# Expert products that need no gates, moved between the query products of a hybrid trunk layer

### Which function is being tuned?

```python
q = (x @ w_q).reshape(n, PEER_HEADS, 2, PEER_HALF)            # 8 heads, 2 halves of 128
s = einsum('nhpd,hpkd->nhpk', q, sub_keys)                    # 128 keys per half
top_s, top_i = top_k(s, 16)
cand_s = top_s[:, :, 0, :, None] + top_s[:, :, 1, None, :]    # 256 candidates per head
best_s, pos = top_k(cand_s, 16)
idx = take_along_axis(cand_i, pos, axis=-1)                   # one of 16384 experts
gate = softmax(best_s, axis=-1)
hid = gelu(einsum('td,thkd->thk', xb, u_tab[ib]))
out = einsum('thk,thkd->td', hid * gb, v_tab[ib])
```

### Which lines change?

The order of the 24 products and 8 score steps is written out in one list (q a query product, p an expert product, s the scores of a head). The scores of head 0 follow the second query product; later ones have three or two products between them; one expert product stands ahead of each of the scores of heads 2, 4, 5 and 7, and four behind the last. The weight stream on the host is put in the same order; TensorE's loop over the heads and those of ScalarE and SyncE become straight code. ScalarE's exponential of the gates stands ahead of the evacuation of the last two expert products, as it did.

```diff
--- before.py
+++ after.py
@@ -50,6 +50,13 @@
 PLAIN = KEPT - NTB
 BLOCKS = (0, 128, 256, 384, T - 128)
 NBL = len(BLOCKS)
+
+QUERY_ORDER = ("q q s q q q s q p s q q q s q p s q q p s q q q s q p s" + " p" * 4).split()
+F_STEPS = []
+for _step in QUERY_ORDER:
+    F_STEPS.append((_step, sum(1 for kind, _n in F_STEPS if kind == _step)))
+F_PRODUCTS = [step for step in F_STEPS if step[0] != "s"]
+assert len(F_PRODUCTS) == KD + PLAIN and F_STEPS[-1] == ("p", PLAIN - 1)
 
 Y_PARTS = ((0, 4), (4, 8), (8, 12), (12, 14), (14, KD))
 
@@ -474,14 +481,11 @@
         peel(sp, KD // 2, x_again)
 
         sp.dma_start(keys[:, :, :], keys_in).then_inc(S["keys_in"], 16)
-        with loop(sp, 0, KD // 2) as i:
-            loads(HPF + 2 * i, 4)
-
-
-        for k in range(PLAIN):
-            loads(HPG + k, 2)
-            sp.wait_ge(S[f"evacuated{k % 2}"], EV_G[k % 2] + k // 2 + 1)
-            sp.dma_start(hid_d[k, :, :], gl[k % 2][:, :]).then_inc(S[f"hid_kept{k % 2}"], 16)
+        for j, (kind, k) in enumerate(F_PRODUCTS):
+            loads(HPF + j, 2)
+            if kind == "p":
+                sp.wait_ge(S[f"evacuated{j % 2}"], EV_F[j % 2] + j // 2 + 1)
+                sp.dma_start(hid_d[k, :, :], gl[k % 2][:, :]).then_inc(S[f"hid_kept{k % 2}"], 16)
         with loop(sp, 0, NTB // 2) as i:
             for u in range(2):
                 loads(HPG + PLAIN + 2 * i + u, 2)
@@ -786,29 +790,25 @@
         norm(1)
 
 
-        def queries(h):
-            for u in range(2):
-                if not isinstance(h, int):
-                    act.wait_ge(S["score_ps"], h)
-                act.wait_ge(S["piece_used"], P_F + 4 * h + 2 * u + 2)
-                act.activation(halves(qh[u][:, :]), both(u), ACT.Copy).then_inc(S[f"evacuated{u}"], 1)
-
-        peel(act, H, queries)
-
-        def plain(k):
+        def query(n, j):
+            h, u = divmod(n, 2)
+            if h:
+                act.wait_ge(S["score_ps"], h)
+            act.wait_ge(S["piece_used"], P_F + 2 * j + 2)
+            act.activation(halves(qh[u][:, :]), both(j % 2), ACT.Copy).then_inc(S[f"evacuated{j % 2}"], 1)
+
+        def plain(k, j):
 
             if k >= 2:
                 act.wait_ge(S[f"hid_kept{k % 2}"], 16 * (k // 2))
-            act.wait_ge(S["piece_used"], P_G + 2 * k + 2)
-            act.activation(halves(gl[k % 2][:, :]), both(k % 2), ACT.Gelu).then_inc(S[f"evacuated{k % 2}"], 1)
-
-        for k in range(PLAIN - 2):
-            plain(k)
-
-        act.wait_ge(S["shifted"], H)
-        act.activation(gate[:, :, :, :], gate[:, :, :, :], ACT.Exp).then_inc(S["gate_exp"], 1)
-        for k in range(PLAIN - 2, PLAIN):
-            plain(k)
+            act.wait_ge(S["piece_used"], P_F + 2 * j + 2)
+            act.activation(halves(gl[k % 2][:, :]), both(j % 2), ACT.Gelu).then_inc(S[f"evacuated{j % 2}"], 1)
+
+        for j, (kind, n) in enumerate(F_PRODUCTS):
+            if (kind, n) == ("p", PLAIN - 2):
+                act.wait_ge(S["shifted"], H)
+                act.activation(gate[:, :, :, :], gate[:, :, :, :], ACT.Exp).then_inc(S["gate_exp"], 1)
+            (query if kind == "q" else plain)(n, j)
         act.wait_ge(S["pickT_ps"], 1)
         flat = aux[:, :, :].rearrange("p a b -> p (a b)")
         for x in range(3):
@@ -1652,11 +1652,14 @@
         peel(pe, KD // 2, e)
         norm_sum(1, KD - 1, 1, stop=True)
 
-        def scores(h, first=False):
-            for u in range(2):
-                pe.wait_ge(S[f"evacuated{u}"], EV_F[u] + h + 1)
-            if not first:
+        def scores(h):
+            for u in range(2):
+                j = F_PRODUCTS.index(("q", 2 * h + u))
+                pe.wait_ge(S[f"evacuated{j % 2}"], EV_F[j % 2] + j // 2 + 1)
+            if h:
                 pe.wait_ge(S["scores_read"], h)
+            else:
+                pe.wait_ge(S["keys_in"], 16)
             for b, t0 in enumerate(BLOCKS):
                 for u in range(2):
                     c = (b % 2) * 256 + u * NK
@@ -1664,17 +1667,13 @@
                                      start=True, stop=True)
             last.then_inc(S["score_ps"], 1)
 
-        product(HPF, 0, 0, EV_F[0], xh, xl, 2, chunk_ready(1))
-        product(HPF + 1, 0, 1, EV_F[1], xh, xl, 2)
-        pe.wait_ge(S["keys_in"], 16)
-        product(HPF + 2, 0, 0, EV_F[0] + 1, xh, xl, 2)
-        scores(0, True)
-        product(HPF + 3, 0, 1, EV_F[1] + 1, xh, xl, 2)
-        with loop(pe, 2, H) as h:
-            product(HPF + 2 * h, 0, 0, EV_F[0] + h, xh, xl, 2)
-            scores(h - 1)
-            product(HPF + 2 * h + 1, 0, 1, EV_F[1] + h, xh, xl, 2)
-
+        j = 0
+        for kind, n in F_STEPS:
+            if kind == "s":
+                scores(n)
+            else:
+                product(HPF + j, 0, j % 2, EV_F[j % 2] + j // 2, xh, xl, 2, None if j else chunk_ready(1))
+                j += 1
 
         def turn():
             pe.wait_ge(S["pick_done"], 1)
@@ -1709,10 +1708,6 @@
                           between=lambda t: unit(6 * c + AFTER.index(t)) if t in AFTER else None)
                     unit(6 * c + 5)
 
-        product(HPG, 0, 0, EV_G[0], xh, xl, 2)
-        scores(H - 1)
-        for k in range(1, PLAIN):
-            product(HPG + k, 0, k % 2, EV_G[k % 2] + k // 2, xh, xl, 2)
         turn()
         pe.wait_ge(S["pickT_done"], 1)
         peel(pe, NTB // 2, gmats)
@@ -1815,13 +1810,16 @@
                                   pieces(f["w_br_sc"][0]).reshape(KD, 1, 128, 1024)], axis=1
                                  ).reshape(-1, 128, 1024))
     stream += [pieces(z_w), pieces(gdn_w), pieces(f["w_br_dn"][0])]
-    stream += [pieces(f["w_o"][0]), pieces(f["peer_wq"][0])]
+    stream += [pieces(f["w_o"][0])]
+    wq = pieces(f["peer_wq"][0]).reshape(KD, 2, 128, 1024)
 
     u = f["peer_u"][0].reshape(NK, NG, G2, 2, NPIECE, 128).transpose(1, 2, 3, 5, 4, 0).reshape(NG, 2 * G2, 128, 1024)
 
     v = f["peer_v"][0].reshape(NK, NG, G2, KD // 2, 2, 128).transpose(1, 3, 0, 4, 2, 5).reshape(
         NG, KD // 2, 128, 1024)
-    stream += [u[g] for g in range(1, EARLY)] + [u[0]] + [v[g] for g in range(EARLY - 1)]
+    early = np.concatenate([u[g] for g in range(1, EARLY)], axis=0)
+    stream += [(wq if kind == "q" else early.reshape(KEPT, 2, 128, 1024))[n] for kind, n in F_PRODUCTS]
+    stream += [early[2 * PLAIN:], u[0]] + [v[g] for g in range(EARLY - 1)]
     for g in range(EARLY - 1, NG - 1):
         stream += [u[g + 1], v[g]]
     stream.append(v[NG - 1])
```

### Where does the old version spend its time?

One profiled execution on the slowest core, in us unless ns is written; L12 is line 12 of the kernel. 1 busy time (PEld: TensorE's weight loads), 2 busy tenths in 40 slices (PEclk: granted clock), 3 DMA queues, 4 the chain that ended last, 5 costly groups with the idle time before them and its releaser, 6 DMA issues.

```text
span 5970.3 us, 104856 instructions
## 1 busy us (share of the span) xinstructions
PE 5698.3 (95%) x42614; PEld 5611.7 (94%) x42614; DVE 2183.2 (37%) x3873; ACT 594.4 (10%) x971; POOL 2798.3 (47%) x1576
## 2 busy tenths in 40 slices
PE   8999999999999987988899999999999999999998
PEld 7998888999999977978899999999999999999997
DVE  7933232221242069788533222222222222222223
ACT  3310000100110010122100000000000000000000
POOL 3443333333455434422355555555555555555553
PEclk9999998999999988999999999999999999999999
DMA  2331111222334221234433222222222222222222
GB/s 101 94 97 57 60 61 61 70 66 79 109 119 146 99 69 59 80 125 150 156 129 108 93 96 92 93 98 90 101 90 98 93 98 90 101 90 90 100 91 82
DMA packets 229423, 563.98 MB, mean 94 GB/s; under 512 B 53520, under 2 KB 102928, under 8 KB 224016
## 3 DMA queue, kind: packets, MB, share of 16 engines
q1 hardware_dynamic: 229136, 559.46, 28.0%
HBM read 488.65 MB, written 70.74 MB: 94 GB/s over the span
## 4 chain that ended last, share of the span: by engine, by line
PE 86%; DVE 5%; issue 3%; ACT 1%; DVEq 1%; DMA 0%; POOL 0%; SPq 0%; ACTq 0%; POOLq 0%
PE ps L1434 78%; PE aux L1541 4%; PE aux L1701 2%; DVE ob L1345 1%; PE aux L1609 1%; PE aux L1453 1%; PE aux L1608 1%; DVE oa L1343 0%; DVE ti L1270 0%; DVE sel L1314 0%; DVE mrall L1271 0%; ACT pp L706 0%; PE aux L1553 0%; DVE ti L1278 0%; DVE tv L1267 0%
## 5 line engine op out<-in xcount | busy, mean ns | idle before, releaser
L1434 PE MATMUL ps<-xh,wh 128*128 128x288 f32 x7968 | 2414.2, 303 | 35.5 <-DVE xl L918 33.3
L1434 PE MATMUL ps<-xl,wh 128*128 128x288 f32 x7968 | 2374.6, 298 | 2.1 <-issue 2.1
L1434 PE MATMUL ps<-xh,wl 128*128 128x288 f32 x7968 | 2365.4, 297 | 0.0
L555 POOL CAST wh<-wr 128x1024 fp32r<-128x1024 f32 x786 | 830.0, 1056 | 3067.1 <-PE ps L1434 1712.4
L557 POOL TENSOR_TENSOR wl<-wr,wh 128x1024 fp32r<-128x1024 f32 x786 | 1968.2, 2504 | 63.0
L1434 PEld LDWEIGHTS ps<-xh,wh 128*128 128x128 f32 x7968 | 1517.5, 190 | 49.8 <-issue 30.8
L1434 PEld LDWEIGHTS ps<-xl,wh 128*128 128x128 f32 x7968 | 1520.8, 191 | 4.3 <-issue 2.4
L1434 PEld LDWEIGHTS ps<-xh,wl 128*128 128x128 f32 x7968 | 1523.3, 191 | 0.0
L1434 PE MATMUL ps<-yh,wh 128*128 128x288 f32 x4608 | 1373.2, 298 | 9.3 <-DVE yl L1364 4.7
L1434 PE MATMUL ps<-yl,wh 128*128 128x288 f32 x4608 | 1365.1, 296 | 0.0
L1434 PE MATMUL ps<-yh,wl 128*128 128x288 f32 x4608 | 1360.4, 295 | 0.0
(11 more groups left out here) (222 smaller groups left out, 2717.7 us busy)
## 6 DMA issues: line engine op xcount, KB each, us to landing
wr<-in_w SPq DMA_DIRECT2D x786, 512.0 KB, 3.3
gates_s<-gbuf SPq DMA_DIRECT2D x12, 3072.0 KB, 11.9
gtile<-gates_s SPq DMA_DIRECT2D x32, 1152.0 KB, 6.0
qkv<-qkv_s SPq DMA_DIRECT2D x9, 768.0 KB, 6.0
hid_s<-gl SPq DMA_DIRECT2D x20, 288.0 KB, 11.7
gl<-hid_s SPq DMA_DIRECT2D x20, 288.0 KB, 4.1
mg<-in_x SPq DMA_DIRECT2D x4, 1152.0 KB, 9.6
qkv_s<-lo SPq DMA_DIRECT2D x16, 288.0 KB, 3.0
```

The lines of the kernel that those rows point to most:

```text
L555: pool.tensor_copy(wh[u][:, :, :], wr[u][:, :, :]).then_inc(S["hi_done"], 1)
L1434: mm_ = pe.matmul(ps[slot][:, half, 0:HT], a[w][:, t, :], b[:, k, cols], start=first and t == tiles_[0] and x == 0, stop=last and t == til ...
```

### How fast was the old version?

| | |
|---|---|
| time, median of 3 | 5968.07 us (5967.83 to 5975.09) |
| profiled execution | 5972.14 us, span 5970.3 us |
| granted TensorE clock, mean share of full speed | 0.968 |
| TensorE busy | 5698.3 us (95%) |
| VectorE busy | 2183.2 us (37%) |
| GpSimd busy | 2798.3 us (47%) |
| ScalarE busy | 594.4 us (10%) |
| a ScalarE evacuation of 128x576 | 652 ns |

### What was expected?

VectorE's top-16 chain was to replace TensorE's seven products behind the last scores as what ends last. Transposes 29 us earlier, less 2 for the clock, plus 1 to 2 for shorter heads: about 28 us, so 5940 us, between 5932 and 5949.

### What happened to the run time?

Faster: a run takes 0.51% less time than it did.

| | before | after |
|---|---|---|
| time, median | 5971.58 us (4 runs) | 5940.77 us (4 runs, 5934.53 to 5942.5) |
| ratio, 95% interval | | 0.9949 [0.9934, 0.9964] |
| profiled execution: span | 5970.3 us | 5939.5 us |
| mean granted TensorE clock | 0.968 | 0.969 |
| TensorE busy | 5698.3 us | 5695.8 us |

The kernel became 30.8 us faster, by the medians and by the two spans alike. TensorE's busy time hardly changed (2.5 us less); what went is waiting.

What follows compares the result with a forecast made beforehand.

Steps and rivals of the forecast that it cites:

- the wait for head 1: VectorE at head 1: must wait for three products, 2.5 us lost, starting at 2209.5 us instead of 2218.49.
- The waits at the scores nearly vanish: TensorE at the scores: five waits, 44.8 us in all, nearly vanish; it reaches head 7 at 249 us, VectorE admits at 252.
- A new wait at the transposes: TensorE ahead of the transposes: idle about 20 us, as only four products (51.2 us) stand behind the last scores.
- VectorE becomes the chain that ends last: End of the query part: VectorE's gates, ready at 2492.5 us, set the transposes, 29 us earlier than before.
- VectorE starts earlier: Head 0: scores one product earlier, at about 2166 us instead of 2177.65; VectorE starts at 2168.5.
- Head lengths: VectorE's heads: head 1 to head 7 keep 241.8 us; some longer heads may shorten, 2 us gained.
- The clock gives back 2 us: TensorE at the transposes: clock at the lower level for a few microseconds after the wait, 2 us given back.
- The rival with the other outcome: VectorE's heads: denser GpSimd splits stretch each by 4 us, eating the whole gain, about 5971 us; chance of same time 0.04.

### Why was the prediction right?

The main cause, as measured: the query part ends when VectorE has completed its top-16 chain over eight heads and TensorE has done what stands behind the last scores, and the change shortened both. Before, VectorE had its gates at 2501.4 us, but seven expert products (89.6 us) stood behind the last scores, and the transposes waited for TensorE until 2521.31. With four behind them, VectorE's chain became the last one. With the scores of head 0 one product earlier, that chain also began 10.6 us sooner (first maxima at 2169.83 instead of 2180.44). The transposes started at 2488.74 us, 32.6 us earlier, and 1.8 us of that was given back behind them. The kernel went from 5971.58 to 5940.77 us. The mechanism was as forecast; one step of the forecast, the wait for head 1, did not happen, and its number came right by luck.

- *The waits at the scores nearly vanish.* They fell from 44.8 us in five to 4.7 us in one. The forecast was that TensorE reaches head 7 about 3 us before VectorE admits it, 249 against 252 us behind the first scores. Measured from there it was 246.2 against 250.9. The 249 was a slip of the sum: eighteen products of 12.8 us and seven score steps of 2.25 us are 246. With only the old order put back in the new code all five waits returned (44.6 us) and the time was 5969.62 us, so the order makes the difference and not the straight code.
- *A new wait at the transposes, because only four products are left behind the last scores.* Forecast about 20 us, measured 14.6. The gates were ready at 2488.7 us instead of the forecast 2492.5.
- *VectorE becomes the chain that ends last.* Shown by adding work to it: 10.8 us of needless additions behind the last head moved the transposes by 10.8 us against the first maxima, and the kernel took 5952.51 us.
- *VectorE starts earlier.* Forecast 2168.5 us for head 0, measured 2169.83. With the scores of head 0 moved alone the kernel took 5961.53 us, 0.14% less than before. With these scores at their old place and the expert products between the scores kept, it took 5951.84 us, 0.36% less. Together that is 0.50% against the 0.51% of the whole, well within their intervals.
- *Head 1 must wait for three products, 2.5 us lost. This did not happen.* Forecast start 2209.5 us, measured 2210.62, but VectorE waited for no scores there; its only such wait in the part is the one ahead of head 0. The scores of head 1 were written from 2207.5 to 2209.9 us, while VectorE was still at head 0 until 2210.6. TensorE and then VectorE in the kernel after, and VectorE before:

```profile
L1666 PE MATMUL aux<-keys,qh x20: 273/275/275, 2207.5 to 2209.6; 128*128 128x128 f32 x20
```

```profile
2201.91 5.70 DVE L1314 TENSOR_TENSOR sel<-sel,tif 128x1280 f32<-128x1280 f32 x2
2207.82 2.88 DVE L1319 TENSOR_REDUCE pick<-sel 128x1280 f32 x2 [0.22 <-DVE sel L1314]
2210.62 2.07 DVE L1267 MAX8 tv<-aux 128x8 f32<-128x128 f32 x10
```

```profile
2212.49 2.90 DVE L1314 TENSOR_TENSOR sel<-sel,tif 128x1280 f32<-128x1280 f32 x2
2215.61 2.88 DVE L1319 TENSOR_REDUCE pick<-sel 128x1280 f32 x2 [0.22 <-DVE sel L1314]
2218.41 2.07 DVE L1267 MAX8 tv<-aux 128x8 f32<-128x128 f32 x10
```

Head 0 itself took 41.2 us instead of 38.4 before, by one pair of operations that took 5.70 us instead of 2.90; it met a subtraction of GpSimd (2202.74 to 2206.26 us), which it had not met before. Without that, VectorE would have been free at about 2207.8 us and would have waited 2.1 us. So the number was met by another cause of the same size.
- *Head lengths.* From head 1 to head 7 the forecast kept the old 241.8 us, less 2 for heads that might shorten; they took 237.9 (2210.62 to 2448.54). From head 7's first maxima to the gates it was 40.1 us instead of 41.2. These two gains of 3.9 and 1.1 us, less the 1.1 us by which head 1 started later than forecast, are the small terms by which 28 forecast became 30.8.
- *The clock gives back 2 us.* Measured 1.8: the transposes took 3.38 us instead of 1.65, and the rest of the kernel stayed as long as before to 0.1 us. Kernels without a wait at the transposes differ by 1.8 us in this stretch, so a match this close is in part luck.
- *The rival with the other outcome did not come in sum.* In it GpSimd's splits of the weights come denser and stretch each head by 4 us. The clearest case is head 0, 2.8 us longer, but the later heads became shorter by more. Seven heads took 278.7 us (2169.83 to 2448.54) against 279.8 before (2180.44 to 2460.26). The heads meet the splits at other places, but not more expensively in sum.

A reading that would have failed here: 44.8 us of TensorE waits are filled, so 44.8 us are won. The waits are what is left over when one engine is ahead. With six instead of four expert products behind the last scores TensorE waited 25.9 us at the scores instead of 4.7 and none at the transposes, and the transposes came only 7.6 us later.

### What carries over to other kernels?

Where two engines run side by side and hand over at both ends, write down two sums, not the waits: the slower engine's chain from its first input to its last output, and what the other engine still has to do behind the last hand-over. Work that depends on nothing belongs in the gaps until the second sum falls below the first. Beyond that only an earlier first input or a shorter chain helps; here 14.6 us of TensorE's time still stand empty at the transposes.

### What did the hardware show that was not expected?

A head takes between 38.4 us (2249.96 to 2288.41) and 41.2 us (head 0, from its very first maximum at 2169.42 to 2210.62) on VectorE in the kernel after, with the same instructions. The difference goes with GpSimd's splits. VectorE in the kernel after, one stretch in the timeline (start, us, instruction; x2 stands for two in a row):

```profile
2316.93 2.89 DVE L1309 TENSOR_TENSOR sel<-cst,posf 128x1280 f32<-128x1280 f32 x2
2319.97 5.70 DVE L1314 TENSOR_TENSOR sel<-sel,tif 128x1280 f32<-128x1280 f32 x2
```

GpSimd in the same stretch:

```profile
2313.87 2.40 POOL L561 TENSOR_TENSOR wl<-wr,wh 128x1024 fp32r<-128x1024 f32 x1
2319.14 1.58 POOL L559 CAST wh<-wr 128x1024 fp32r<-128x1024 f32 x1 [2.88 <-issue]
2320.80 3.53 POOL L561 TENSOR_TENSOR wl<-wr,wh 128x1024 fp32r<-128x1024 f32 x1
```

Where the two engines overlap, two VectorE operations take 5.70 us instead of 2.89, and GpSimd's split is longer as well: 1.58 instead of 1.04 us for the cast and 3.53 instead of 2.40 for the subtraction. It is so in all seven traces of this case. They hold 224 of these VectorE operations (32 in each), which meet the splits at different places. The 117 that overlap no subtraction (at most 0.04 us) took 1.48 to 1.49 us each, also where a cast of GpSimd ran beside them. The 107 that overlap one for 1.26 us or more took 2.09 to 3.69 us. The rows fit a simple picture, in which whichever of the two begins later stands until the other has ended. The subtraction above begins at 2320.80 us, the VectorE operation beside it ends 1.26 us later, and the subtraction takes 1.13 us more than alone; the next VectorE operation begins at 2321.99 and ends 1.35 us behind the subtraction, about its own 1.49. No run here moved a split on purpose with all else the same, so this picture is read from the timelines and not shown by an experiment. The Trainium skill, GPSIMD Engine Reference, section Specifications, says that GpSimd shares its interfaces to SBUF with VectorE and contends with VectorE instructions that have two SBUF inputs. The trace agrees with it for these two forms: 5.70 us for a pair that meets a subtraction, 2.89 us for a pair that meets none.
